# Requesting the down weights of a mixture-of-experts loop in a second DMA queue, with the down products one expert later

## The edit

The down products of an expert move behind the gate-and-up products of the next one, so the order of use of the pieces is: gate-and-up 0, gate-and-up 1, down 0, gate-and-up 2, down 1, and so on; the down products of the last expert stand behind the loop. SyncE requests only gate-and-up pieces (after the first nine). ScalarE requests the down pieces in its own queue, the two of an expert right behind the tanh of the same expert. The eight buffers are given out in the order of use. The turn's ScalarE steps are put in another order, the bias product comes third instead of second, and each turn's first product waits for all ScalarE steps of the turn before. The loop is shifted by two turns: turns 0 and 1 stand ahead of it, and two or more behind it.

```diff
--- before.py
+++ after.py
@@ -204,7 +204,7 @@
         hb = sb("hb", [P, 2 * KT])
         msc = sb("msc", [P, P])
         nf = sb("nf", [P, KT])
-        loops = sb("loops", [P, 1], I32)
+        loops = sb("loops", [P, 2], I32)
         PS = ctx.enter_context(nc.psum_tensor("PS", [P, 8, 512], F32))
 
         g_d = nc.dram_tensor("g_d", (VH, T), F32).ap()
@@ -307,16 +307,18 @@
         CHOICE = ["logits", "max", "negm", "gt", "eq", "ngt", "cum", "ok", "sel"]
         O_dve = Steps(sem("o_dve"), ["Y0", "gp0", "h00", "hw00", "h01", "hw01", "ms0", "ev0", "ev1", "h10", "hw10", "ev2"]
                       + [c + "0" for c in CHOICE] + ["h11", "posm0", "ev3", "ms1", "hw11"]
-                      + [c + "1" for c in CHOICE] + ["posm1", "cmax", "c64", "c128", "c192", "csum", "csum2", "loops",
+                      + [c + "1" for c in CHOICE] + ["posm1", "cmax", "c64", "c128", "c192", "csum", "csum2", "rounds", "loops",
                                                      "exs", "sum", "rec", "gate0", "gate1"])
 
         E_pe0 = Steps(sem("e_pe"), ["gather", "trX"])
-        E_pe = Steps(E_pe0.sem, ["gather", "scatter0", "scatter1", "trH", "trX", "trS"], before=2)
+        E_pe = Steps(E_pe0.sem, ["gather", "scatter0", "scatter1", "trX", "trH", "trS"], before=2)
         E_act0 = Steps(sem("e_act"), ["xg", "xT", "ST"])
-        E_act = Steps(E_act0.sem, ["th", "xg", "hidT", "xT", "ST", "Y"], before=3)
+        E_act1 = Steps(E_act0.sem, ["th", "xg", "xT", "hidT", "ST"], before=3)
+        E_act = Steps(E_act0.sem, ["th", "Y", "xg", "xT", "hidT", "ST"], before=2)
         E_dve0 = Steps(sem("e_dve"), ["S0", "S1", "SG0", "SG1", "next"])
         E_dve = Steps(E_dve0.sem, ["S0", "S1", "g", "u", "p", "hid", "y0", "y1", "y2", "y3", "SG0", "SG1", "next"],
                       before=5)
+        L_act = Steps(sem("l_act"), ["Y"])
         L_pe, L_dve = Steps(sem("l_pe"), ["scatter0", "scatter1"]), Steps(sem("l_dve"), ["y0", "y1", "y2", "y3"])
         onehot_ready = sem("onehot_ready")
         F_act = Steps(sem("f_act"), ["ss0", "ss1"])
@@ -337,6 +339,21 @@
         M_BANKS = ((0, 1, 6), (2, 3, 7))
 
         EXTRA = len(HOMES)
+
+        def gate_up_at(p, k, first=False):
+
+            return k // 2 if first else NPIECE * p - 2 + k // 2
+
+        def down_at(p, f):
+
+            return NPIECE * p + 2 + f // 4
+
+        def part(i):
+
+            if i < 4:
+                return 0, i
+            e, k = 1 + (i - 4) // NPIECE, (i - 4) % NPIECE
+            return (e, k) if k < 4 else (e - 1, k)
 
         def spot(i, r):
 
@@ -523,7 +540,8 @@
 
             def fill_piece(i, r):
 
-                (s, lap), e, k = spot(i, r), (ROUND * r + i // NPIECE) % NE, i % NPIECE
+                (s, lap), (e, k) = spot(i, r), part(i)
+                e = (ROUND * r + e) % NE
                 if i > EXTRA:
                     sp.wait_ge(piece_used[s], lap)
                 if k < 4:
@@ -543,14 +561,16 @@
                     sp.wait_ge(s_, 1 if s in (4, 5, EXTRA) else KT // 2)
                 fill_piece(i, 0)
             n = ROUND * NPIECE
-            for i in range(EXTRA + 1, n):
-                fill_piece(i, 0)
+            for i in range(EXTRA + 1, n - 2):
+                if part(i)[1] < 4:
+                    fill_piece(i, 0)
             sp.wait_ge(*O_dve.past("loops"))
-            n_rounds = sp.value_load(loops[0:1, 0:1], min_val=NE // ROUND, max_val=4 * NE // ROUND)
-
-            with sp.Fori(0, n_rounds - 1) as r:
-                for i in range(n, 2 * n):
-                    fill_piece(i, r)
+            last_round = sp.value_load(loops[0:1, 1:2], min_val=NE // ROUND - 1, max_val=4 * NE // ROUND - 1)
+
+            with sp.Fori(0, last_round) as r:
+                for i in range(n - 2, 2 * n - 2):
+                    if part(i)[1] < 4:
+                        fill_piece(i, r)
 
             out_v = out.rearrange("(n p) d -> n p d", p=P)
             for n in range(NT):
@@ -971,6 +991,7 @@
                 ins = tr(PS[:, SC, n * P:(n + 1) * P], gpad[:, n, :, :].rearrange("p a e -> p (a e)"), ident)
             ins.then_inc(*O_pe.ends("trg"))
             n_rounds = pe.value_load(loops[0:1, 0:1], min_val=NE // ROUND, max_val=4 * NE // ROUND)
+            last_round = pe.value_load(loops[0:1, 1:2], min_val=NE // ROUND - 1, max_val=4 * NE // ROUND - 1)
             pe.wait_ge(bgu_loaded, 32)
             pe.wait_ge(bdown_loaded, 32)
 
@@ -981,13 +1002,29 @@
                                  Y[half * CAP:(half + 1) * CAP, :], start=True, stop=True)
                     ins.then_inc(*steps.ends(f"scatter{n}", r))
 
-            def turn(r, p):
+            def down(r, at):
+                for f in range(FT):
+                    s, lap = spot(at(f), r)
+                    if f % 4 == 0:
+                        pe.wait_ge(piece_loaded[s], 16 * (lap + 1))
+                    for half in range(2):
+                        ins = mm(PS[half * CAP:(half + 1) * CAP, DN, :], hidT[:, f % 4, f // 4, :],
+                                 piece(s)[:, (f % 4) * D + half * 512:(f % 4) * D + (half + 1) * 512],
+                                 start=(f == 0), stop=(f == FT - 1))
+                    if f % 4 == 3:
+                        ins.then_inc(piece_used[s], 1)
+
+            def turn(r, p, first=False):
                 it = ROUND * r + p
+                A_ = E_act1 if first else E_act
 
                 pe.wait_ge(onehot_ready, it + 1)
-                pe.wait_ge(E_act.sem, E_act.before + it * len(E_act.names) - 1)
-                for k in (0, BIAS, *range(1, KT)):
-                    s, lap = spot(p * NPIECE + k // 2, r)
+                if first:
+                    pe.wait_ge(*E_act0.past("ST"))
+                else:
+                    pe.wait_ge(E_act.sem, E_act.before + it * len(E_act.names))
+                for k in (0, 1, BIAS, *range(2, KT)):
+                    s, lap = spot(gate_up_at(p, k, first), r)
                     if k != BIAS and k % 2 == 0:
                         pe.wait_ge(piece_loaded[s], 16 * (lap + 1))
                     for t, bank_ in enumerate((GATE, UP)):
@@ -1005,37 +1042,32 @@
                     if k != BIAS and k % 2:
                         ins.then_inc(piece_used[s], 1)
 
-
+                if not first:
+                    down(r, lambda f: down_at(p, f))
                 pe.wait_ge(*E_dve.past("S1", it))
                 gather().then_inc(*E_pe.ends("gather", it))
-                pe.wait_ge(E_act.sem, E_act.before + it * len(E_act.names))
+                if not first:
+                    pe.wait_ge(*E_act.past("Y", it))
                 pe.wait_ge(E_dve.sem, E_dve.before + it * len(E_dve.names))
                 scatter(E_pe, it)
+                pe.wait_ge(*A_.past("xg", it))
+                tiles_turned(XG, xgs, E_pe, "trX", it)
                 pe.wait_ge(*E_dve.past("hid", it))
                 tiles_turned(DN, ehid, E_pe, "trH", it)
-                pe.wait_ge(*E_act.past("xg", it))
-                tiles_turned(XG, xgs, E_pe, "trX", it)
                 for n in range(NT):
                     ins = tr(PS[:, GATE, n * P:(n + 1) * P], SG[:, n, :], ident)
                 ins.then_inc(*E_pe.ends("trS", it))
-                pe.wait_ge(*E_act.past("hidT", it))
-                for f in range(FT):
-                    s, lap = spot(p * NPIECE + 4 + f // 4, r)
-                    if f % 4 == 0:
-                        pe.wait_ge(piece_loaded[s], 16 * (lap + 1))
-                    for half in range(2):
-                        ins = mm(PS[half * CAP:(half + 1) * CAP, DN, :], hidT[:, f % 4, f // 4, :],
-                                 piece(s)[:, (f % 4) * D + half * 512:(f % 4) * D + (half + 1) * 512],
-                                 start=(f == 0), stop=(f == FT - 1))
-                    if f % 4 == 3:
-                        ins.then_inc(piece_used[s], 1)
-
-            for p in range(ROUND):
-                turn(0, p)
-            with pe.Fori(1, n_rounds) as r:
-                for p in range(ROUND):
+
+            turn(0, 0, True)
+            turn(0, 1)
+            with pe.Fori(0, last_round) as r:
+                for p in range(2, 2 + ROUND):
                     turn(r, p)
+            for p in range(2, ROUND):
+                turn(last_round, p)
             pe.wait_ge(E_act.sem, E_act.before + n_rounds * (ROUND * len(E_act.names)))
+            down(last_round, lambda f: ROUND * NPIECE - 2 + f // 4)
+            pe.wait_ge(*L_act.past("Y"))
             pe.wait_ge(E_dve.sem, E_dve.before + n_rounds * (ROUND * len(E_dve.names)))
             scatter(L_pe, 0)
 
@@ -1266,29 +1298,43 @@
             A(flat(ST), PS[:, 4, 0:T], ACT.Copy).then_inc(*E_act0.ends("ST"))
             act.wait_ge(*O_dve.past("loops"))
             n_rounds = act.value_load(loops[0:1, 0:1], min_val=NE // ROUND, max_val=4 * NE // ROUND)
-
-            def turn(r, p):
```

(64 more changed lines are left out.)

## The program it belongs to

```python
D_MODEL, SEQ, N_EXPERTS, TOP_K, D_EXPERT = 1024, 256, 32, 4, 1024
...
        h = h + mix @ w_out[l]
        hn = rms_norm(h, norm_ffn_w[l])
        h = h + moe_ffn(hn, router_w[l], router_b[l], moe_w_gate_up[l], moe_b_gate_up[l],
                        moe_w_down[l], moe_b_down[l])
    return rms_norm(h, norm_final_w)
...
    # moe_ffn: top-4 choice, softmax of the four logits as gates, rows grouped by expert
    def expert_block(args):
        xb, e = args
        gu = xb @ w_gu[e] + b_gu[e]
        gate, up = gu[:, :D_EXPERT], gu[:, D_EXPERT:]
        gate = jnp.minimum(gate, SWIGLU_LIMIT)
        up = jnp.clip(up, -SWIGLU_LIMIT, SWIGLU_LIMIT)
        hid = (up + 1.0) * (gate * jax.nn.sigmoid(SWIGLU_ALPHA * gate))
        return hid @ w_down[e] + b_down[e]
...
    y = jnp.zeros((n_tok, d), jnp.float32).at[row_tok].add(y_rows.astype(jnp.float32) * row_w[:, None])
```

## The kernel as it stood

| what | value |
|---|---|
| time, median of 3 runs | 1440.28 us (1438.44 to 1440.42) |
| the profiled execution: its time, its span | 1438.96 us, 1437.1 us |
| TensorE granted clock, mean over the span | 0.999 |
| PE busy | 1382.9 us (96%) |
| DVE busy, ACT busy | 435.0 us (30%), 219.2 us (15%) |
| DMA | 474.76 MB, of which queue q1 (SyncE) 472.37 MB |
| chain that ended last | PE 70%, DMA 27%, DVE 2%, ACT 1% |
| expert weights, 192 pieces of 2,048 KB | median 31.5 us (gate and up) and 35.3 us (down) from issue to landing |

### Its profile

How to read it: one execution, slowest core, us unless ns; L and a number is a source line. 1 busy time by engine, 2 the same in 40 slices (tenths; PEclk the granted TensorE clock), 3 DMA queues, 4 the chain that set the end, 5 groups by cost and what they waited for, 6 DMA issues and landing times.

```text
span 1437.1 us, 17302 instructions
## 1 busy us (share of the span) xinstructions
PE 1382.9 (96%) x6860; PEld 734.2 (51%) x6860; DVE 435.0 (30%) x1058; ACT 219.2 (15%) x481; POOL 34.5 (2%) x35
## 2 busy tenths in 40 slices
PE   9999999999999999999999999989999999999996
PEld 8888888888888543333333333323333333333332
DVE  4688555441100231221231131112211131112213
ACT  2444222221000011111111011001110011001111
POOL 0000010010000000000000000000000000000000
PEclk9999999999999999999999999999999999999999
DMA  8462424232846599999999999999999999999995
GB/s 302 140 228 95 152 88 144 77 122 74 312 157 276 201 373 406 429 425 428 428 428 428 428 430 429 427 429 429 427 429 430 429 427 429 430 428 428 429 429 219
DMA packets 59143, 474.76 MB, mean 330 GB/s; under 512 B 19024, under 2 KB 23520, under 8 KB 29280
## 3 DMA queue, kind: packets, MB, share of 16 engines
q1 hardware_dynamic: 57008, 472.37, 79.7%
q10 hardware_dynamic: 2096, 1.84, 0.4%
HBM read 471.56 MB, written 2.64 MB: 330 GB/s over the span
## 4 chain that ended last, share of the span: by engine, by line
PE 70%; DMA 27%; DVE 2%; ACT 1%; issue 0%; POOLq 0%; SPq 0%; POOL 0%; DVEq 0%
PE PS L1003 19%; DMA ring<-moe_gu 14%; PE PS L599 13%; DMA late<-moe_gu 12%; PE PS L1027 10%; PE PS L709 4%; PE PS L744 3%; PE PS L980 3%; PE PS L946 3%; PE PS L699 2%; PE PS L897 2%; PE PS L952 2%; PE PS L722 1%; PE PS L657 1%; PE PS L796 1%; PE PS L782 0%
## 5 line engine op out<-in xcount | busy, mean ns | idle before, releaser
L1003 PE MATMUL PS<-ring,cqk 128*64 128x512 f32 x1520 | 343.8, 596 | 30.2 <-DMA ring<-moe_gu 30.2
L1003 PEld LDWEIGHTS PS<-ring,cqk 128*64 128x64 f32 x1520 | 104.3, 137 | 262.3 <-issue 200.0
L1840 DVE TENSOR_SCALAR og<-PS 128x512 f32<-128x512 f32 x32 | 22.1, 692 | 685.2 <-PE PS L1003 685.2
L599 PE MATMUL PS<-xnT,ring 128*128 128x256 f32 x896 | 206.1, 381 | 0.0
L599 PEld LDWEIGHTS PS<-xnT,ring 128*128 128x128 f32 x896 | 166.0, 190 | 21.4
L1027 PE MATMUL PS<-ring,cv 128*64 128x512 f32 x768 | 171.4, 595 | 0.0
L1003 PE MATMUL PS<-late,cqk 128*64 128x512 f32 x528 | 120.8, 596 | 10.1 <-DMA late<-moe_gu 9.7
L1027 PEld LDWEIGHTS PS<-ring,cv 128*64 128x64 f32 x768 | 53.0, 137 | 101.3 <-issue 95.9
L1273 ACT ACTIVATE thv<-og 128x512 f32<-128x512 f32 x32 | 20.2, 630 | 530.7 <-DVE og L1840 530.7
L1826 DVE TENSOR_TENSOR h<-h,PS 128x512 f32<-128x512 f32 x132 | 81.9, 682 | 8.2 <-PE PS L980 8.1
L1003 PEld LDWEIGHTS PS<-late,cqk 128*64 128x64 f32 x528 | 36.2, 137 | 90.4 <-issue 70.4
(11 more groups left out here) (253 smaller groups left out, 1153.6 us busy)
## 6 DMA issues: line engine op xcount, KB each, us to landing
ring<-moe_gu SPq DMA_DIRECT2D x95, 2048.0 KB, 31.5
ring<-moe_down SPq DMA_DIRECT2D x48, 2048.0 KB, 35.3
late<-moe_gu SPq DMA_DIRECT2D x33, 2048.0 KB, 31.5
late<-moe_down SPq DMA_DIRECT2D x16, 2048.0 KB, 35.3
ring<-w_gdn SPq DMA_DIRECT2D x20, 1024.0 KB, 6.8
ring<-w_rg SPq DMA_DIRECT2D x8, 1024.0 KB, 9.8
ring<-w_gates SPq DMA_DIRECT2D x8, 1024.0 KB, 4.9
ring<-w_bg SPq DMA_DIRECT2D x8, 1024.0 KB, 4.8
```

Source lines behind the costliest of these rows:

```text
L599: ins = mm(PS[:, bank_, t * T:(t + 1) * T], ring4[:, slot, t, k, :], xnT[:, k, :], start=(k == 0), stop=(k == KT - 1))
L1003: ins = mm(PS[half * CAP:(half + 1) * CAP, bank_, :], lhsT, rhs, start=(k == 0), stop=(k == KT - 1))
L1840: v.tensor_scalar(eg_, bank(0), LIMIT, None, ALU.min).then_inc(*S.ends("g", it))
```

## On the chip

Run time went up by 0.91%.

The changed kernel takes 1452.88 us in the median of four runs (1451.89 to 1454.22), against 1440.23 us before (1438.44 to 1440.42): a ratio of 1.0091, 95% interval [1.0079, 1.0104]. That is 12.65 us more, where 1453 us had been forecast. The profiled execution of the changed kernel took 1454.22 us, with a span of 1452.4 us.

A forecast was written before the change was run, and what follows sets the result against it. The prediction took the weight transfers to bound the loop. To 1440.3 us it added 6 us of idle transfers at the start and 7 us of products at the end: 1453 us, range 1445 to 1461 us.

The forecast's parts named there:

- The transfers bound the loop, and a second queue neither speeds nor slows them: Whole expert loop: the same 192 pieces move, 4.9 us per piece at 428 GB/s; two queues share this rate, not raise it.
- At the end about 7 us: Behind the last gate-and-up piece: the down products of the expert before, 7.07 us, come ahead of the last expert's, 7 us more.
- The late request of the last two down pieces: End: requested 5 us after the last gate-and-up piece lands, taking 9.8 us; TensorE is busy about 16 us, so little added.
- At the start about 6 us: First turns: transfers idle because requests come later, 3.8 us and an estimated 2.5 us, together 6 us.
- given back nowhere: After the start: the 6 us of idle transfers are not recovered later in a loop bound by transfers.
- 3.8 us of idle transfers because the first request comes later: First turn: the first freed buffer goes to ScalarE's queue behind the tanh; SyncE's first request follows the second piece, 3.8 us later.
- an estimated 2.5 us because down requests wait for a tanh: First turns: the second and third buffers of expert 1 also wait for a tanh, another 2.5 us of idle transfers.
- The new order of the products was put at nothing: Start of the loop: the forecast's 6 us came from late requests alone, with no term for the order of the products.
- the nine first pieces as landed when the first turn starts: Start: the nine pieces requested ahead have landed when the first turn starts, read from slice 15 at 373 GB/s.
- Between the start and the end the change costs nothing: Middle of the loop: the forecast's sum has no term there, only 6 us at the start and 7 us at the end.

## Afterwards

### Why the forecast was right in sum, and wrong in one cause

The change costs 12.65 us (1440.23 to 1452.88 us), in two places: 7.55 us at the end and 5.8 us at the start of the expert loop in the profiled pair. At the end TensorE now has the down products of the last expert but one between the last gate-and-up products and its last down products. With three quarters of these products left out the end came 5.15 us sooner in the trace, as much as they take. At the start the transfers idle longer, half of it because requests wait for a tanh and half because of the new order of the products.

- **The transfers bound the loop, and a second queue neither speeds nor slows them.** Right. On the plateau the changed kernel moves 426 to 430 GB/s; the kernel before moves 425 to 430 (the forecast read 427 to 430, but the 18th slice has 425, which changes nothing). Late in the loop two experts take 58.73 us before (1350.72 to 1409.45 us) and 58.71 us after (1358.49 to 1417.20 us). The Trainium skill says under "Issuing engines are not separate DMA queues" in DMA: Bandwidth & Descriptors that transfers started by ScalarE, SyncE or GpSimd run on the same 16 DMA engines and interleave. The trace agrees: down pieces land 15.3 us after issue instead of 35.3, and the whole is no faster.
- **At the end about 7 us, because TensorE's products stand in series behind the last gate-and-up piece.** Right, 7.55 us measured. Between the start of the products on the last gate-and-up piece and the last down products there were 8.67 us before (1409.45 to 1418.12) and there are 16.29 after (1417.20 to 1433.49). The difference is 6.87 us of down products of the expert before, and 0.75 us in which TensorE waits for ScalarE's copies of the hidden values and the selection, which the forecast left out. The 0.75 us are read from the trace; no run takes them away.
- **The late request of the last two down pieces adds little at the end.** Right. The transfers idle for some 8 us, to about 1422 us. With these two pieces requested by SyncE in time the idle stretch is gone, and the kernel takes 1452.65 us for 1452.88: TensorE has other products to do until 1432.7 us.
- **At the start about 6 us, because requests come late, and given back nowhere.** The size came out right, 5.8 us in the profiled pair (4.8 and 4.9 in two other profiles with the same start), but by luck: two errors cancel. This is the step that failed. The forecast had two terms, 3.8 us of idle transfers because the first request comes later, and an estimated 2.5 us because down requests wait for a tanh.
  - *"Given back nowhere" failed.* With ScalarE's requests moved ahead of the tanh, and the products as in the change, the transfers are 6.0 us further after the first 50 us of the loop (387 for 336 GB/s), so the two terms together were well sized. But in the next 10 us that kernel runs out of free buffers and moves 285 GB/s, where the one with the late requests moves 426, and 3.3 us come back. After 100 us the wait for the tanh has cost 2.6 us.
  - *The new order of the products was put at nothing, and costs 3.0 us.* With all requests made as soon as a buffer is free, in one queue, the kernel is still 1.3 MB or 3.0 us behind the kernel before after 100 us, and the same holds in two queues (39.16 MB for 39.20). Each turn takes longer, 28.2 us for 27.0, as its first product waits 1.0 to 1.2 us for VectorE's selection, so that the eleventh request behind the first nine comes 3.4 us later. That the first turn releases four buffers instead of six matters less: the second turn starts 21.15 us behind it instead of 27.04, and the next five requests come 1 to 2 us later. This division is read from the times of the requests; no run takes the wait away.
  - The forecast also took the nine first pieces as landed when the first turn starts. In the kernel before 350 GB/s were still moved from 512 to 516 us. As both kernels have this, it changes the difference little.
- **Between the start and the end the change costs nothing.** Right: the forecast's sum has no term there, and at the last gate-and-up piece the kernels are hardly further apart (5.8 us) than after the first 100 us of the loop (5.7 us). The delay behind the tanh costs only while the transfers have no backlog. With the first three down requests moved back to SyncE the idle time came a turn later (395 GB/s for 423 from 573 to 613 us), and the kernel gained about 1 us (1451.77 us). From 615 us to the last gate-and-up piece all kernels move 427 to 428 GB/s.

With the products in the new order and one queue the kernel took 1443.16 us, 9.7 us less than the change. Then the last down pieces follow in the stream, the last gate-and-up products are done before the 190th piece lands, and the expert before no longer stands in the way: from that landing to the end it takes 28.3 us, with 35.2 in the change and 27.65 before. So the new order of the products alone costs 0.7 us at the end, and it costs 7.55 us together with the order of arrival that the second queue brings. The second queue with the products in their old order was not tried.

### What to carry to other kernels

In a loop bound by transfers, count first what each order of products leaves to do behind the last transfers, and when it releases each buffer in the first turns, the waits of its products included; what lies between was hidden here. A second DMA queue changed here which piece lands first, not how much lands. A request that waits for an unrelated result costs only while nothing else is outstanding, and part of that comes back where prompt requests would have run out of free buffers. So look for idle transfers in the first turns and in the last one, and find out by moving a request alone whether TensorE can use what comes earlier.

### What the runs showed of the hardware

Profiles of kernels that do the same work ahead of the experts differ there by 1.5 to 2 us, and the granted clock in the first 20 us goes with it. These are rows of the windows from 10 to 20 us, the kernel before first and the changed one second, both in a stretch whose work the change doesn't touch:

```profile
10.00:20.00 10.00, 10.00 (x72) 9.33 (x71) 5.10 (x20) 0.54 (x3) 0.00 (x0) 1.00 1.05 392
```

```profile
10.00:20.00 10.00, 10.00 (x64) 9.15 (x62) 4.91 (x19) 0.54 (x3) 0.00 (x0) 0.83 1.03 386
```

The granted clock is 0.83 in the second: it is 0.50 from 16 to 18 us, the lower of the two levels (1.2 GHz), where the first has 1.00 (2.4 GHz). TensorE is busy all the time in both, and from 10 to 14 us it does 39 products in both. In the whole 10 us it gets 64 products done instead of 72, and the same step of the chain starts at 28.30 us instead of 26.64, 1.66 us later. Of the experiments' profiles two show 0.83 as well and start their first expert at 514.2 us, and three show 1.00 and start it at 512.6 to 512.7 us. Why the clock falls in some executions and not in others, no run shows. Two profiles are best compared from a common event, here the first expert's first product.
